# Reordered weight splits, key and query halves and first exponentials in the attention stage of a two-layer encoder trunk (fp32 matmuls in three fp32r products)

## The chip, the cores and the metric

One core of one Trainium2 chip. The metric is the device time of one execution in microseconds (us). Before the change it is 1071.61 us, the median of 3 runs (1071.55 to 1072.2).

## The reference

512 tokens of width 1024 pass two layers, each followed by a SwiGLU feed-forward part. Layer 0 is a gated linear recurrence; layer 1, which the change touches, is attention over a window of two chunks of 64 tokens, with 16 query heads that share 2 key/value heads, a learned sink per head and a linear distance bias:

```python
def swa_sink_attention(hn, w_q, sinks, w_o, k, v):
    q = (hn @ w_q).reshape(B, nc, CHUNK, N_KV_HEADS, GROUP, HEAD_DIM)
    s = jnp.einsum('bcqkgd,bcwkd->bckgqw', q, kw).astype(jnp.float32) * (HEAD_DIM ** -0.5)
    s = jnp.where(valid, s + alibi[None, None], NEG_INF)
    m = jnp.maximum(jnp.max(s, axis=-1, keepdims=True), sink)
    p = jnp.exp(s - m)
    p = p / (jnp.sum(p, axis=-1, keepdims=True) + jnp.exp(sink - m))
    o = jnp.einsum('bckgqw,bcwkd->bcqkgd', p.astype(vw.dtype), vw)
    return o.reshape(B, S, N_Q_HEADS * HEAD_DIM) @ w_o
```

All of it is in float32, and the output is (1, 512, 1024).

## The kernel before

**Halves.** Each float32 operand of a matmul is split into a high half (a copy rounded to fp32r) and a low half (the operand less its high half). A product is three matmuls: high by high, low by high, high by low. A weight tile of 128 x 1024 is split by `split_hi(t)` on ScalarE (line 836, one cast) and by `split_lo(t)` on VectorE (line 1382, one subtraction). Both keep a strict order of tiles.

**Slots.** The high and low halves of tile `t` lie in slot `t % 4` of `w_hi` and `w_lo`. `split_hi(t)` therefore waits until TensorE has counted tile `t - 4` as done. The first two tiles of the attention stage, `T_KV` and `T_KV + 1`, have places of their own (`early_kv_hi`, `early_kv_lo`), and the wait of the tiles four later is on them nevertheless:

```python
                elif t >= 4:
                    act.wait_ge(tiles_done, upto(t - 4))
```

**Numbers of tiles.** `T_KV` holds the keys' weights, `T_KV + 1` those of the queries of head pair 0, `T_V = T_KV + 2` those of the values, `T_KV + 3` those of head pair 1, and `T_Q + m` with `T_Q = T_KV + 2` those of pair m from 2 on. So `T_Q + 2` waits for the keys' tile, `T_Q + 3` for the tile of pair 0, `T_Q + 4` for the values' tile, `T_Q + 5` for the tile of pair 1. The raw weights of `T_Q + 2` to `T_Q + 7` have buffers of their own and are loaded long before.

**TensorE's order.** After the last token blocks of the feed-forward part (`boundary`), TensorE runs the keys' tile, pair 0's tile, a part of the values' tile, and then: `scores(0)` (line 2491), the rest of the values' tile, half of pair 1's columns, `turn_v` (line 2473, transposes of `v_diag`), the rest of pair 1's tile, two eighths of pair 2's tile, `scores(1)`, the rest of pair 2's tile, `turn_p(0)` (line 2519, transposes of the divided exponentials), `scores(2)`, five eighths of pair 3's tile, `turn_p(1)`, the rest, and `values(0)`. From there it repeats for pairs of pairs. Query columns are lines 2047 to 2049. `scores(m)` waits for the low half of q and, for m = 0, of k; `turn_v` waits for `v_diag`; `turn_p(m)` waits for both engines' parts of `divided(m)`, and from m = 1 on also for `p_low(m - 1)`.

**ScalarE's order around the change**, all by hand: `k_hi` (line 1267), `split_hi(T_Q+2)`, `q_high(0)` (line 1274), `split_hi(T_Q+3)`, a one-column `Exp` that brings the table of exponentials (line 1278), `v_diag` (line 1282, two copies), `split_hi(T_Q+4)`, `q_high(1)`, `exponentials(0)` (line 1294). Then for each pair m: `divided(m)` (line 1305, four multiplications of the group's head 1), `split_hi(T_Q+m+5)`, `exponentials(m+1)` and `p_high(m)` (line 1311); `p_high` comes behind the exponentials for m = 0, 2, 4.

**VectorE's order**: `k_lo` (line 1905), `q_low(0)` (line 1921), `split_lo(T_Q+2)`, `biased(0)` (line 1937, bias and row maximum), `row_max(0)` (lines 1949 and 1950), the halves of v for its first four chunks, `q_low(1)`, the halves of v for the rest, `biased(1)`, `divided(0)` (lines 1955, 1956 and 1960), `row_max(1)`, `q_both(2)` (lines 1914 and 1916: both halves of q, in two parts of 256 tokens), `split_lo(T_Q+3)`, `divided(1)`, `p_low(0)` (line 1965), `biased(2)` and so on.

SyncE issues the loads and GpSimd the bias tables (`alibi`); neither has an instruction in the change. `tiles_done`, `w_hi_ready` and `w_lo_ready` count upwards, and `upto(t)` gives the count that stands for tile t.

Of the kernel before, what the change touches and what calls it, by code (L numbers as in the profile page):

```python
# [29 lines left out]
T_Q = T_KV + 2  # L30
Q_TILE = [T_KV + 1, T_KV + 3] + [T_Q + m for m in range(2, DC)]
T_O = T_Q + DC
# [43 lines left out]
PAIRS_H = HEADS // 2  # L76
# [63 lines left out]
def chunk_of(t):  # L140

    return 0 if t < T_GU[1] else 1


def upto(t):

    return sum(pair_of_seven(i) is None and chunk_place(i) is None for i in range(t + 1))
# [50 lines left out]
def trunk(nc, x, a_w_in, a_conv_w, a_conv_b, a_w_rg, a_b_rg, a_w_ig, a_b_ig, a_lam, a_w_out,  # L198
# [137 lines left out]
    with ExitStack() as ctx:  # L336
# [237 lines left out]
        s_ready = sem("s_ready")  # L574
# [229 lines left out]
        def _(act):  # L804

            def split_hi(t):

                if t >= T_END:
                    return
                if is_gate_tile(t):  # L810
                    which = t % 8 - R_TILE
                    act.wait_ge(ri_landed[which], 96 * (t // 8 + 1))
                elif own_raw(t) is not None:
                    act.wait_ge(own_landed[own_raw(t)], 16)
                else:
                    act.wait_ge(raw_landed[t % 4], raw_count(t))
                if early_place(t) is not None:
                    if t < T_KV:
                        act.wait_ge(ylo_ready, RC)
                    elif t < T_GU[1]:  # L820
                        act.wait_ge(hidlo_ready, plain_row(0, C0 - 1) + 1)
                        act.wait_ge(unit_done, unit(0, 4))
                    else:
                        act.wait_ge(o_ready, PAIRS_H)
                elif t >= 4 and pair_of_seven(t - 4) is not None:
                    f = pair_of_seven(t - 4)[0]
                    act.wait_ge([p2_done, p6_done, p3_done, p5_done][t % 4], SEVEN * (f + 1))
                elif t >= 4 and chunk_place(t - 4) is not None:
                    f, i = chunk_of(t), t % 4
                    act.wait_ge(unit_done, unit(f, 4, 2) if i == 0 else unit(f, 5, i - 1))  # L830
                elif t >= 4:
                    act.wait_ge(tiles_done, upto(t - 4))
                if is_gate_tile(t):
                    nc.scalar.copy(w_hi[:, t % 4, 0:RI_COLS], ri_raw[:, t % 8 - R_TILE, :]).then_inc(w_hi_ready, 1)
                else:
                    nc.scalar.copy(halves(t)[0], raw_of(t)).then_inc(w_hi_ready, 1)  # L836
# [425 lines left out]
            boundary(1)  # L1262


            act.wait_ge(tiles_done, upto(T_KV))
            act.wait_ge(kpad_ready, 1)
            nc.scalar.mul(k_hi[:, CHUNK:], bank(0), HD ** -0.5).then_inc(khi_ready, 1)
            split_hi(T_Q + 2)

            def q_high(m):  # L1270
                act.wait_ge(tiles_done, upto(Q_TILE[m]))
                if m >= 2:
                    act.wait_ge(s_ready, 2 * (m - 2) + 2)
                nc.scalar.copy(q_hi[:, m % 2, :], bank(Q_BANK[m])).then_inc(qhi_ready, 2)

            q_high(0)
            split_hi(T_Q + 3)
            nc.scalar.activation(std[:, 35:36], eps[:, 0:1], ACT.Exp)
            act.wait_ge(tiles_done, upto(T_V))
            for g in range(2):  # L1280
                head = slice(HD * g, HD * g + HD)
                ins = nc.scalar.copy(v_diag[head, :, g, :], ps[head, 2, :].rearrange("p (c n) -> p c n", n=CHUNK))
            ins.then_inc(vdiag_ready, 1)
            split_hi(T_Q + 4)
            q_high(1)

            def exponentials(m, js):
                if js[0] == 0:
# [19 lines left out]
            def p_high(m, odd):  # L1308

                act.wait_ge(pt_ready, 2 * m + odd + 1)  # L1310
                nc.scalar.copy(p_hi[:, odd, :, m % 2, :], turned_p(odd)).then_inc(phi_ready, 1)

            def o_high(u, half):
                act.wait_ge(o_ready, 2 * u + 2 - half)
                nc.scalar.copy(o_hi[:, 2 * u:2 * u + 2, half * HS:half * HS + HS], two_outputs(half)).then_inc(ohi_ready, 1)

            for m in range(-1, PAIRS_H):
                if m >= 2 and m % 2 == 0:
                    o_high(m // 2 - 1, 1)
                if m >= 0:  # L1320
                    divided(m)
                if m >= 2 and m % 2 == 0:
                    o_high(m // 2 - 1, 0)
                if m >= 0 and T_Q + m + 5 < T_O + 4:
                    split_hi(T_Q + m + 5)
                even = m in (0, 2, 4)
                if m >= 0 and not even:
                    p_high(m, 0)
                    p_high(m, 1)
                if m + 1 < PAIRS_H:  # L1330
                    exponentials(m + 1, [0, 1])
                if m + 1 < PAIRS_H:
                    exponentials(m + 1, [2, 3])
                if even:
                    p_high(m, 0)
                    p_high(m, 1)
            o_high(PAIRS_H // 2 - 1, 1)
            o_high(PAIRS_H // 2 - 1, 0)

# [22 lines left out]
        def _(dve):  # L1362
# [7 lines left out]
            def split_lo(t):  # L1370

                if t >= T_END:
                    return
                dve.wait_ge(w_hi_ready, upto(t))
                if t == 1:
                    dve.wait_ge(w_lo_ready, 1)
                if is_gate_tile(t):
                    v.tensor_tensor(w_lo[:, t % 4, 0:RI_COLS], ri_raw[:, t % 8 - R_TILE, :],
                                    w_hi[:, t % 4, 0:RI_COLS].bitcast(F32), ALU.subtract).then_inc(w_lo_ready, 1)
                else:  # L1380
                    hi, lo = halves(t)
                    v.tensor_tensor(lo, raw_of(t), hi.bitcast(F32), ALU.subtract).then_inc(w_lo_ready, 1)  # L1382
# [225 lines left out]
            def ffn(f):  # L1608
# [287 lines left out]
                for k in range(C0 + CK, FC - LAST_K):  # L1896
# [4 lines left out]
            boundary(1)  # L1901


            dve.wait_ge(khi_ready, 1)
            v.scalar_tensor_tensor(out=k_lo[:, CHUNK:], in0=bank(0), scalar=HD ** -0.5, in1=k_hi[:, CHUNK:].bitcast(F32),
                                   op0=ALU.mult, op1=ALU.subtract).then_inc(klo_ready, 1)
            def q_both(m, parts):
                dve.wait_ge(tiles_done, upto(Q_TILE[m]))
                dve.wait_ge(s_ready, 2 * (m - 2) + 2)
                dve.wait_ge(qhi_ready, 2 * m)  # L1910
                n = S // parts
                for part in range(parts):
                    tok = slice(part * n, part * n + n)
                    v.tensor_copy(q_hi[:, m % 2, tok], bank(Q_BANK[m])[:, tok]).then_inc(qhi_ready, 2 // parts)
                    dve.wait_ge(qhi_ready, 2 * m + (part + 1) * 2 // parts)
                    v.tensor_tensor(q_lo[:, m % 2, tok], bank(Q_BANK[m])[:, tok], q_hi[:, m % 2, tok].bitcast(F32),
                                    ALU.subtract).then_inc(qlo_ready, 2 // parts)
# [4 lines left out]
                    .then_inc(qlo_ready, 2)  # L1922

            q_low(0)
            split_lo(T_Q + 2)

            def biased(m, pair):

# [49 lines left out]
            for half in range(2):  # L1978
                dve.wait_ge(v_turned, half + 1)
                v.tensor_copy(v_hi[:, 4 * half:4 * half + 4, :], turned_v(half)).then_inc(vhi_ready, 1)  # L1980
                dve.wait_ge(vhi_ready, half + 1)
                v.tensor_tensor(v_lo[:, 4 * half:4 * half + 4, :], turned_v(half),
                                v_hi[:, 4 * half:4 * half + 4, :].bitcast(F32), ALU.subtract).then_inc(v_ready, 1)
                if half == 0:
                    q_low(1)
            biased(1, 0)
            biased(1, 1)

            for m in range(PAIRS_H):
                if m not in (1, 3, 5):  # L1990
                    divided(m)
                if m >= 2 and m % 2 == 0:
                    o_low(m // 2 - 1, 1)
                if m == 0:
                    row_max(1)
                elif m + 1 < PAIRS_H:
                    biased(m + 1, 0)
                    biased(m + 1, 1)
                    if 0 < m < PAIRS_H - 2:
                        row_max(m + 1)  # L2000
                if m >= 2 and m % 2 == 0:
                    o_low(m // 2 - 1, 0)
                if m + 2 == PAIRS_H:
                    split_lo(T_O + 3)
                if m in (0, 2, 4):
                    if m > 0:
                        split_lo(T_Q + 2 + 3 * m // 2)
                    q_both(m + 2, 2)
                    split_lo(T_Q + 3 + 3 * m // 2)
                    divided(m + 1)  # L2010
                p_low(m, 0)
                p_low(m, 1)
                if m + 2 == PAIRS_H:
                    row_max(m + 1)
                if m in (1, 3, 5):
                    split_lo(T_Q + 4 + 3 * (m // 2))
                    q_both(m + 2, 1)
# [616 lines left out]
```

## Time and profile before

| | |
|---|---|
| median of 3 runs | 1071.61 us (1071.55 to 1072.2) |
| the profiled execution, its own time | 1071.88 us |
| its span, first to last instruction | 1070.1 us |
| granted TensorE clock, mean | 1.000 |
| VectorE busy | 858.9 us (80%) |
| ScalarE busy | 618.9 us (58%) |
| GpSimd busy | 52.3 us (5%) |
| stretch 590 to 690 us: PE, DVE, ACT busy | 99.11, 74.87, 67.47 us |
| DMA, mean over the span | 110 GB/s |

The profile is of one execution. In its page, "busy" counts the engine's instructions alone, and matmuls overlap, so that TensorE's busy time has no gap even where each matmul starts before the last one ends. The timeline lists instructions in order of time: the start in us from the beginning of the span, the duration in us, engine, line, operation, what it writes and reads, and how many were merged. Where the engine stood idle before one, the idle time and what ended it stand in brackets. Times in the attention stage lie between 590 and 690 us.

### The profile page before, as it was taken

Reading aid. Unit: us, or ns where it says so; the run is one execution under the profiler, and the core shown is the slowest. Engines: PE = TensorE matmul, PEld = TensorE weight load, DVE = VectorE, ACT = ScalarE, POOL = GpSimd, SP = SyncE. Lnnn points to the kernel's source line nnn. Section 1 sums busy time; section 2 is a strip of 40 time slices with the busy share of each in tenths; the row PEclk is TensorE's granted clock in tenths of the full one; section 3 lists DMA queues with packets and bytes.
Section 4 is the critical chain, followed back from the end, with each engine's and each line's share of the span. In section 5 each row is a group of like instructions: output and inputs, shape, how many; then the busy total and the mean of one; then the engine's idle time right before and its main releaser. Section 6 shows DMA issues by size and latency. Waiting matters only on the chain.

```text
span 1070.1 us, 17761 instructions
## 1 busy us (share of the span) xinstructions
PE 1059.6 (99%) x6817; PEld 953.7 (89%) x6817; DVE 858.9 (80%) x1310; ACT 618.9 (58%) x1127; POOL 52.3 (5%) x86
## 2 busy tenths in 40 slices
PE   8999999999999999999999999999999999999997
PEld 7887887889999999998888988889999999998886
DVE  5878987688888888889877589568888888889874
ACT  6376574555466666656556587555455555556553
POOL 1000000000112222100010100000000000000000
PEclk9999999999999999999999999999999999999999
DMA  6332233242346556462234201152234334352211
GB/s 210 99 109 70 79 110 119 79 118 73 119 135 188 155 171 194 132 228 89 79 99 153 65 2 40 45 152 64 90 105 119 96 103 119 92 201 102 79 40 79
DMA packets 137142, 117.74 MB, mean 110 GB/s; under 512 B 8305, under 2 KB 123105, under 8 KB 137058
## 3 DMA queue, kind: packets, MB, share of 16 engines
q1 hardware_dynamic: 133600, 106.12, 32.1%
q0 software_dynamic: 3456, 10.49, 2.9%
q8 instruction: 54, 0.88, 0.3%
q14 instruction: 30, 0.25, 0.1%
q10 hardware_dynamic: 2, 0.00, 0.0%
HBM read 109.25 MB, written 7.34 MB: 109 GB/s over the span
## 4 chain that ended last, share of the span: by engine, by line
PE 97%; DVE 1%; ACT 1%; issue 0%; DMA 0%; DVEq 0%; ACTq 0%
PE ps L2389 12%; PE ps L2387 12%; PE ps L2385 12%; PE ps L2047 8%; PE ps L2048 8%; PE ps L2049 8%; PE ps L2067 7%; PE ps L2073 7%; PE ps L2069 7%; PE ps L2103 4%; PE ps L2101 4%; PE ps L2102 4%; PE ps L2316 1%; PE ps L2080 1%; PE ps L2491 1%; PE ps L2519 1%
## 5 line engine op out<-in xcount | busy, mean ns | idle before, releaser
L2385 PE MATMUL ps<-t_hi,w_hi 128*128 128x256 f32 x608 | 172.1, 283 | 0.0
L2387 PE MATMUL ps<-t_lo,w_hi 128*128 128x256 f32 x608 | 172.1, 283 | 0.0
L2389 PE MATMUL ps<-t_hi,w_lo 128*128 128x256 f32 x608 | 172.1, 283 | 0.0
L2047 PE MATMUL ps<-x_hi,w_hi 128*128 128x512 f32 (+1 forms) x384 | 137.1, 357 | 0.3 <-DVE w_lo L1382 0.2
L2048 PE MATMUL ps<-x_lo,w_hi 128*128 128x512 f32 (+1 forms) x384 | 135.1, 352 | 0.0
L2049 PE MATMUL ps<-x_hi,w_lo 128*128 128x512 f32 (+1 forms) x384 | 135.0, 352 | 0.0
L1382 DVE TENSOR_TENSOR w_lo<-raw,w_hi 128x1024 fp32r<-128x1024 f32 x73 | 89.0, 1223 | 54.2 <-ACT w_hi L836 53.9
L2389 PE MATMUL ps<-x_hi,w_lo 128*128 128x256 f32 x456 | 129.0, 283 | 0.0
L2387 PE MATMUL ps<-x_lo,w_hi 128*128 128x256 f32 x456 | 129.0, 283 | 0.0
L2385 PE MATMUL ps<-x_hi,w_hi 128*128 128x256 f32 x456 | 129.0, 283 | 0.0
L2385 PEld LDWEIGHTS ps<-t_hi,w_hi 128*128 128x128 f32 x608 | 116.7, 192 | 0.0
L2387 PEld LDWEIGHTS ps<-t_lo,w_hi 128*128 128x128 f32 x608 | 116.7, 192 | 0.0
L2389 PEld LDWEIGHTS ps<-t_hi,w_lo 128*128 128x128 f32 x608 | 116.7, 192 | 0.0
L836 ACT CAST w_hi<-raw 128x1024 fp32r<-128x1024 f32 x74 | 76.9, 1045 | 50.0 <-PE ps L2073 29.4
L2385 PEld LDWEIGHTS ps<-x_hi,w_hi 128*128 128x128 f32 x456 | 87.5, 192 | 0.2
L2387 PEld LDWEIGHTS ps<-x_lo,w_hi 128*128 128x128 f32 x456 | 87.5, 192 | 0.2
L2389 PEld LDWEIGHTS ps<-x_hi,w_lo 128*128 128x128 f32 x456 | 87.5, 192 | 0.0
L2047 PEld LDWEIGHTS ps<-x_hi,w_hi 128*128 128x128 f32 x384 | 72.6, 189 | 11.8 <-issue 1.1
L2049 PEld LDWEIGHTS ps<-x_hi,w_lo 128*128 128x128 f32 x384 | 72.6, 189 | 9.9
L2048 PEld LDWEIGHTS ps<-x_lo,w_hi 128*128 128x128 f32 x384 | 72.6, 189 | 9.1
L1676 DVE TENSOR_TENSOR w_lo<-work,w_hi 128x1024 fp32r<-128x1024 f32 x38 | 46.5, 1224 | 25.9 <-ACT w_hi L1043 25.9
L1043 ACT CAST w_hi<-work 128x1024 fp32r<-128x1024 f32 x38 | 39.8, 1048 | 46.1 <-PE ps L2389 37.0
(288 smaller groups left out, 2587.5 us busy)
## 6 DMA issues: line engine op xcount, KB each, us to landing
raw<-in_ffn_w_gu SPq DMA_DIRECT2D x88, 512.0 KB, 4.8
raw<-in_ffn_w_down SPq DMA_DIRECT2D x28, 512.0 KB, 4.2
raw<-in_a_w_in SPq DMA_DIRECT2D x24, 512.0 KB, 3.9
raw<-in_a_w_out SPq DMA_DIRECT2D x12, 512.0 KB, 3.9
scaled_kv_q<-part POOLq DMA_DIRECT2D x20, 256.0 KB, 3.8
part<-in_b_w_q POOLq DMA_DIRECT2D x32, 128.0 KB, 2.8
xr<-in_ffn_w_down SPq DMA_DIRECT2D x8, 512.0 KB, 7.7
raw<-in_b_w_o SPq DMA_DIRECT2D x16, 256.0 KB, 4.0
```

The costliest lines, as they stand in the source:

```text
L836: nc.scalar.copy(halves(t)[0], raw_of(t)).then_inc(w_hi_ready, 1)
L1382: v.tensor_tensor(lo, raw_of(t), hi.bitcast(F32), ALU.subtract).then_inc(w_lo_ready, 1)
L1676: v.tensor_tensor(w_lo[:, 1, :], work[:, 0, :], w_hi[:, 1, :].bitcast(F32), ALU.subtract).then_inc(lo_s, 1)
L2047: nc.tensor.matmul(out_ps, hi_w, hi_x, start=first, stop=False)
L2048: nc.tensor.matmul(out_ps, hi_w, lo_x, start=False, stop=False)
L2049: return nc.tensor.matmul(out_ps, lo_w, hi_x, start=False, stop=final)
L2067: nc.tensor.matmul(bank(2 * tok + half), hi, w_hi[:, t % 4, n], start=first, stop=False, skip_group_check=True)
L2069: nc.tensor.matmul(bank(2 * tok + half), hi, w_lo[:, t % 4, n], start=False, stop=False, skip_group_check=True)
L2073: ins = nc.tensor.matmul(bank(2 * tok + half), lo, w_hi[:, t % 4, n], start=False, stop=final, skip_group_check=True)
L2385: nc.tensor.matmul(ps[:, b, 0:HS], w_hi[:, slot, cols], hi, start=start, stop=False, skip_group_check=True)
L2387: nc.tensor.matmul(ps[:, b, 0:HS], w_hi[:, slot, cols], lo, start=False, stop=False, skip_group_check=True)
L2389: ins = nc.tensor.matmul(ps[:, b, 0:HS], w_lo[:, slot, cols], hi, start=False, stop=j == DC // 2 - 1, skip_group_check=True)
```

## The change

On ScalarE, `split_hi(T_Q+2)` goes ahead of `k_hi`, `split_hi(T_Q+3)` ahead of `q_high(0)`, and `split_hi(T_Q+4)` ahead of the one-column `Exp` and of `v_diag`. `q_high(1)` is gone: VectorE makes both halves of pair 1's queries, in two parts of 256 tokens. So `exponentials(0)` follows `v_diag`. `split_hi(T_Q+5)` moves from ahead of `exponentials(1)` to behind `p_high(0)`. On VectorE, `split_lo(T_Q+2)` goes ahead of `k_lo`, `split_lo(T_Q+3)` comes from behind `q_both(2)` to ahead of `q_low(0)`, and `row_max(1)` comes ahead of `divided(0)`. TensorE's program is the same.

```diff
@@ ScalarE
+            split_hi(T_Q + 2)
             act.wait_ge(tiles_done, upto(T_KV))
             act.wait_ge(kpad_ready, 1)
             nc.scalar.mul(k_hi[:, CHUNK:], bank(0), HD ** -0.5).then_inc(khi_ready, 1)
-            split_hi(T_Q + 2)
+            split_hi(T_Q + 3)
...
             q_high(0)
-            split_hi(T_Q + 3)
+            split_hi(T_Q + 4)
             nc.scalar.activation(std[:, 35:36], eps[:, 0:1], ACT.Exp)
             act.wait_ge(tiles_done, upto(T_V))
...
             ins.then_inc(vdiag_ready, 1)
-            split_hi(T_Q + 4)
-            q_high(1)
...
-                if m >= 0 and T_Q + m + 5 < T_O + 4:
+                if m > 0 and T_Q + m + 5 < T_O + 4:
                     split_hi(T_Q + m + 5)
...
                 if even:
                     p_high(m, 0)
                     p_high(m, 1)
+                if m == 0:
+                    split_hi(T_Q + 5)
@@ VectorE
+            split_lo(T_Q + 2)
             dve.wait_ge(khi_ready, 1)
...
                                    op0=ALU.mult, op1=ALU.subtract).then_inc(klo_ready, 1)
+            split_lo(T_Q + 3)
+
             def q_both(m, parts):
                 dve.wait_ge(tiles_done, upto(Q_TILE[m]))
-                dve.wait_ge(s_ready, 2 * (m - 2) + 2)
+                if m >= 2:
+                    dve.wait_ge(s_ready, 2 * (m - 2) + 2)
...
             q_low(0)
-            split_lo(T_Q + 2)
...
                 if half == 0:
-                    q_low(1)
+                    q_both(1, 2)
             biased(1, 0)
             biased(1, 1)
+            row_max(1)
...
-                if m == 0:
-                    row_max(1)
-                elif m + 1 < PAIRS_H:
+                if 0 < m < PAIRS_H - 1:
                     biased(m + 1, 0)
                     biased(m + 1, 1)
...
                     q_both(m + 2, 2)
-                    split_lo(T_Q + 3 + 3 * m // 2)
+                    if m > 0:
+                        split_lo(T_Q + 3 + 3 * m // 2)
                     divided(m + 1)
```

## Rows read from the trace of the kernel before

**Rows 1.** The page: TensorE's busy time, its granted clock by slices, the chain, ScalarE's splits.

```profile
PE 1059.6 (99%) x6817; PEld 953.7 (89%) x6817; DVE 858.9 (80%) x1310; ACT 618.9 (58%) x1127; POOL 52.3 (5%) x86
...
PEclk9999999999999999999999999999999999999999
...
PE 97%; DVE 1%; ACT 1%; issue 0%; DMA 0%; DVEq 0%; ACTq 0%
...
L836 ACT CAST w_hi<-raw 128x1024 fp32r<-128x1024 f32 x74 | 76.9, 1045 | 50.0 <-PE ps L2073 29.4
```

**Rows 2.** Waits of TensorE, whole kernel: what waited, us in total, times, longest.

```profile
PE ps L2244 <- DMA gain_row<-in_mix_pre: 2.8, 1, 2.8
```

**Rows 3.** Timeline of TensorE, 604 to 627 us.

```profile
604.84 0.33 PE L2491 MATMUL ps<-k_hi,q_hi 64*128 64x128 f32 x2
...
607.40 0.28 PE L2049 MATMUL ps<-x_hi,w_lo 128*128 128x256 f32 x1
...
608.96 1.08 PE L2473 MATMUL ps<-ident,v_diag 128*128 128x128 f32 x8
...
611.19 0.28 PE L2049 MATMUL ps<-x_hi,w_lo 128*128 128x256 f32 x1
...
613.09 0.33 PE L2491 MATMUL ps<-k_hi,q_hi 64*128 64x128 f32 x2 [0.23 <-DVE q_lo L1921]
...
618.90 1.31 PE L2519 MATMUL ps<-ident,s_sb 64*128 64x64 f32 x10
...
621.87 0.50 PE L2047 MATMUL ps<-x_hi,w_hi 128*128 128x512 f32 x1 [0.22 <-DVE w_lo L1382]
...
626.05 1.34 PE L2519 MATMUL ps<-ident,s_sb 64*128 64x64 f32 x11 [0.44 <-DVE p_lo L1965]
```

**Rows 4.** Timeline of ScalarE, 600 to 607.8 us.

```profile
600.27 0.60 ACT L1267 ACTIVATE k_hi<-ps 128x512 fp32r<-128x512 f32 x1 [4.73 <-PE ps L2049]
...
603.20 0.59 ACT L1274 CAST q_hi<-ps 128x512 fp32r<-128x512 f32 x1 [1.41 <-PE ps L2049]
603.68 1.05 ACT L836 CAST w_hi<-raw_q 128x1024 fp32r<-128x1024 f32 x1
604.75 1.28 ACT L1278 ACT_TABLE_LOAD   x1
606.05 0.20 ACT L1278 ACTIVATE std<-eps 128x1 f32<-128x1 f32 x1
607.72 1.17 ACT L1282 COPY v_diag<-ps 64x512 f32<-64x512 f32 x2 [1.47 <-PE ps L2049]
```

**Rows 5.** Timeline of VectorE, 603 to 621 us.

```profile
603.89 0.69 DVE L1921 TENSOR_TENSOR q_lo<-ps,q_hi 128x512 fp32r<-128x512 f32 x1 [2.30 <-ACT q_hi L1274]
604.50 1.21 DVE L1382 TENSOR_TENSOR w_lo<-raw_q,w_hi 128x1024 fp32r<-128x1024 f32 x1
...
612.25 0.69 DVE L1921 TENSOR_TENSOR q_lo<-ps,q_hi 128x512 fp32r<-128x512 f32 x1 [1.19 <-ACT q_hi L1274]
...
614.18 0.34 DVE L1937 CUSTOM_DVE_ANT_0 s_sb<-ps,alibi,sinks 128x128 f32<-128x128 f32 x1
...
616.75 0.16 DVE L1955 TENSOR_TENSOR sm<-sm 128x8 f32<-128x8 f32 x1
...
619.01 0.42 DVE L1914 CAST q_hi<-ps 128x256 fp32r<-128x256 f32 x1 [0.63 <-PE ps L2049]
...
620.60 1.22 DVE L1382 TENSOR_TENSOR w_lo<-raw_q,w_hi 128x1024 fp32r<-128x1024 f32 x1
```

**Rows 6.** Timeline of ScalarE, 617 to 624 us.

```profile
617.18 1.45 ACT L1305 ACTIVATE s_sb<-s_sb,sm 128x128 f32<-128x128 f32 x4 [1.52 <-DVE sm L1956]
...
619.47 0.40 ACT L1294 ACTIVATE s_sb<-s_sb,sm 128x128 f32<-128x128 f32 x1
...
622.98 1.04 ACT L1311 CAST p_hi<-ps 128x512 fp32r<-128x512 f32 x2
623.92 1.45 ACT L1305 ACTIVATE s_sb<-s_sb,sm 128x128 f32<-128x128 f32 x4
```

## The prediction

> **What bounds the kernel now.** I read the page first. TensorE is busy for 1059.6 us of a span of 1070.1 us, and the chain that ended last is 97% TensorE [rows 1]. So a change of order on ScalarE or VectorE can take away only time in which TensorE stands still, and costs what it makes TensorE stand still. The waits of TensorE come next. The longest, 2.8 us, lies at the very start and waits for a DMA [rows 2]. In the attention stage TensorE's timeline shows three idle gaps: 0.23 us before scores(1), for pair 1's q_lo; 0.22 us before pair 3's columns, for w_lo of tile T_Q+3; 0.44 us before turn_p(1), for p_lo [rows 3]. These 0.89 us are all that the change could win here. All three are in the part of the stage that it reorders.
>
> The timelines of the other two engines come last, for what each wait of the new order would release and when. The reader is to see that ScalarE is idle for 4.73 us before k_hi and 1.41 us before q_high(0), and that TensorE ends both idle times [rows 4]. An instruction put ahead of one of these can use the idle time only if its own wait ends sooner. That is the question on which the change turns.
>
> **When the moved splits may start.** split_hi(t) waits for tile t-4 to be done. T_Q+2 waits for the keys' tile, which is exactly what k_hi waits for. T_Q+3 waits for pair 0's tile, exactly what q_high(0) waits for. T_Q+4 waits for the values' tile, exactly what v_diag waits for. So none of the three moves into the idle time: each starts at the moment at which the urgent instruction behind it could have started, and that instruction comes a split later. The page has such waits of splits on TensorE in plenty: 29.4 of the 50.0 us idle before line 836 [rows 1].
>
> Durations that I use. A split on ScalarE is 1.05 us. Chained instructions of ScalarE start 0.10 us before the last one's end (1.04 us long, 0.94 us to the next) [rows 6], those of VectorE 0.08 us (0.69 long, 0.61 to the next) [rows 5]. So a split costs ScalarE 0.95 and VectorE 1.13 us. A hand-over from ScalarE to VectorE is 0.10 us (603.79 to 603.89), from VectorE to TensorE 0.15 us (612.94 to 613.09), from TensorE to ScalarE 0.04 us (607.68 to 607.72) [rows 3 to 5].
>
> **Part 1, T_Q+2 around the keys.** split_hi starts at 600.27 in k_hi's place, k_hi at 601.22, ending at 601.82 (0.60 long) [rows 4]. VectorE has w_hi at 601.42, splits until 602.63, and makes k_lo from 602.55 to about 603.24, if it takes the 0.69 us of the q_lo of its size [rows 5]. scores(0) starts at 604.84 [rows 3]. Hidden, by 1.6 us; this cover is needed.
>
> **Part 2, T_Q+3 around pair 0's queries.** Pair 0's tile releases ScalarE at 603.20 [rows 4]. The split runs to 604.25, q_high(0) from 604.15 to 604.74. VectorE now has split_lo(T_Q+3) ahead of q_low(0): from 604.35, next instruction 1.13 us on, at 605.48; q_lo ends 0.69 us later, at 606.17. TensorE starts scores(0) at 606.32 in place of 604.84, where it had no wait. Cost: 1.48 us. Queued behind it are the rest of the values' tile and all that follows.
>
> **Part 3, T_Q+4 and the table ahead of v_diag.** The last matmul of the values' tile is at 607.40 and lasts 0.28 us [rows 3]; 1.48 us later it ends at 609.16, and ScalarE starts the split at 609.20. Behind it come the table of exponentials, 1.07 us after the cast's start, and the one-column Exp 1.30 us after that [rows 4]. Before, both lay in the wait for the values' tile and cost nothing; this cover is gone. Load at 610.27, Exp at 611.57, v_diag at 611.67, its two copies 1.17 us: 612.84. turn_v starts at 612.99. TensorE would be there at 608.96 + 1.48 = 610.44. Cost: 2.55 us, of which 0.95 is the split and the most of the rest the table.
>
> The table load is weighed against the notes. In the trace the load's row is 1.28 us, and the Exp starts 0.02 us behind its end [rows 4].
> The Trainium skill (ScalarE: Activation LUTs, What ACT_TABLE_LOAD costs) gives 1283 ns for the load and a drain of about 1380 ns with it, 2.66 us in all; the trace agrees on the first and shows no such gap behind it, and by the page the sum would be some 1.4 us more.
>
> **Part 4, pair 1's queries on VectorE.** Pair 1's tile is done 611.19 + 0.28 - 608.96 = 2.51 us after turn_v starts [rows 3]: 615.50. q_both(1) starts at 615.54 and takes 1.59 us (619.01 to 620.60) [rows 5], until 617.13. Its low halves are made by tokens, so scores(1), due 3.90 us after turn_v (4.13 less the old gap of 0.23) at 616.89, need not wait for its first part; the second is ready near 617.2, and scores(1) asks for it only in its middle. The gap of 0.23 us goes. But VectorE has 0.98 us more of work here (1.59 against 0.61). The two v halves take 1.32 us (612.25 to 614.18 less 0.61): biased(1) starts at 618.45. It takes 2.57 us (614.18 to 616.75), the moved row_max(1) some 0.2 (an estimate: two instructions the size of the 0.16 us one of line 1955) [rows 5], so divided(0) begins at 621.22. ScalarE's part follows 0.43 us later (616.75 to 617.18) and lasts 1.45 us [rows 5, 6]: 623.10. turn_p(0) can start at 623.25. TensorE is due there at 612.99 + 3.90 + 5.81 (613.09 to 618.90) = 622.70 [rows 3]. Cost: 0.55 us.
>
> **Part 5, the first exponentials and T_Q+5.** exponentials(0) start near 612.8, take about the 3.5 us of pair 1's (619.47 to 622.98) [rows 6] and are over at 616.3, five microseconds before VectorE comes to divided(0). So their being early brings nothing. exponentials(1) start at 623.00, p_high(0) 3.51 us later at 626.51, split_hi(T_Q+5) at 627.45, and only then divided(1), from 628.40 to 629.85. turn_p(1) starts at 630.00. TensorE is due 6.49 us after turn_p(0) (7.15 less the gaps of 0.22 and 0.44, both gone) [rows 3], at 629.74. Cost: 0.26 us. The w_lo of T_Q+3 and T_Q+2 are long ready.
>
> turn_p(1) is then at 630.00 against 626.05 [rows 3], 3.95 us late; as a sum, 1.48 + 2.55 - 0.23 + 0.55 - 0.22 - 0.44 + 0.26. The other two engines are 3.5 us late (exponentials(1) at 623.00 against 619.47 [rows 6]), less than TensorE, and from here on every order is the old one, with no gap of TensorE's that a slack larger by 0.4 us could open. No DMA and no queue of SyncE or GpSimd is moved. The forecast is 4.0 us more. The profiled execution's own time of 1071.88 us becomes 1075.9 us; it stood 0.27 us above the median, so the median becomes 1075.6 us.
>
> Unknowns: the seven or so hand-overs, each between 0.04 and 0.15 us in the rows, give 0.5 us either way; that parts 4 and 5 cost nothing or twice as much gives 0.8 us either way. This case's own range is 1074.7 to 1076.5.
>
> **Rivals.**
> A, the splits find their count reached and run in the idle time. Were the waits of T_Q+2 to T_Q+4 already over when ScalarE comes to them, the first two would lie in the 4.73 us before k_hi and the third behind q_high(0), where a split lies now. q_lo, k_lo and v_diag would be on time and the old gaps would close: 1071.61 - 0.89 = 1070.7 us, not slower. It decides as soon as T_Q+3's wait ends more than 1.5 us before 603.20. For it: the slots of T_Q+2 and T_Q+3 are not used by the two tiles that are waited for, so nothing in the data asks for these waits. Against it: the code waits for the count all the same. Chance 0.08.
>
> B, the table comes earlier. If the load is placed ahead of the split's wait, it is hidden and v_diag starts at 610.15, ends at 611.32, turn_v starts at 611.47: 1.5 us less, 1074.1 us. Against it: the load is now right before its Exp, with Exp's line [rows 4]. Chance 0.08.
>
> C, the table holds ScalarE longer than its row. In the old order 1.47 us of waiting lay behind the Exp [rows 4], so the trace bounds what is hidden there by that: 1.47 us more, 1077.1 us; below, nothing more. Chance 0.07.
> The Trainium skill's figure of 2.66 us for a switch (same page and section) would make it 1.38 us more, about 1077.0 us.
>
> D, the clock falls. TensorE's idle time of 2.55 us (part 3) is followed by matmuls at 1.2 GHz in place of 2.4 GHz. If that took in the 3.90 us up to scores(1), they would last twice as long: 1079.5 us. Against it: the granted clock is full in every slice, the first one too, whose idle time is 2.8 us [rows 1, 2]. Chance 0.03.
> The Trainium skill (TensorE: Matmul & The Clock Gate, What you observe) has the clock at half until the engine has been active for a while; the first slice of this trace does not show it.
>
> **How the numbers follow.** My case has 0.74, A 0.08, B 0.08, C 0.07, D 0.03. The range of 1073.6 to 1077.1 us takes in my case with its own range, B and C, and leaves out A, D and a tail. A measurement of this kernel can tell about 0.2%, 2.1 us, from no change. A is within that, with a tail of smaller costs than I sum: same 0.12. Faster by over 0.2% would need more than the gaps hold: 0.02. Slower: 0.86.
>
> **What would show it.** Right: k_hi near 601.2 us; w_hi of T_Q+3 at 603.2 and q_hi behind it; TensorE's timeline with a gap of about 1.4 us before scores(0), released by q_lo, and one of about 2.5 us before turn_v, released by v_diag, with the table load between the cast and v_diag; smaller gaps before turn_p(0) and turn_p(1), released by ScalarE's line for divided. Wrong: k_hi still at 600.27 with w_hi casts ahead of it in the idle time (A); a table load at about 605 us (B); more than 0.1 us between the Exp and v_diag's start (C); a PEclk digit below 9 (D).

## The result and the profile after

The changed kernel takes 1077.11 us (median of 5 runs, 1076.01 to 1077.41) against 1071.76 us (median of 5, 1071.55 to 1072.2): 5.35 us more, a ratio of 1.0047 with a 95% interval of 1.0032 to 1.0061. Slower, as forecast; the forecast was 1075.6 us, and the measured median lies at the upper edge of the range, 1077.1 us, and above the range of my own case, which ended at 1076.5 us. The profiled execution took 1076.49 us, with a span of 1074.7 us and a mean granted clock of 0.997.

TensorE's busy time and the chain, on the page of the changed kernel:

```profile
PE 1061.2 (99%) x6817; PEld 955.1 (89%) x6817; DVE 859.9 (80%) x1313; ACT 618.6 (58%) x1126; POOL 52.5 (5%) x86
...
PEclk9999999999999999999999999999999999999999
...
PE 97%; ACT 1%; DVE 1%; issue 0%; DMA 0%; DVEq 0%; ACTq 0%
```

The waits of TensorE, whole changed kernel (total, times, longest):

```profile
PE ps L2248 <- DMA gain_row<-in_mix_pre: 2.8, 1, 2.8
PE ps L2256 <- DVE work L1406: 1.4, 2, 0.9
PE ps L2477 <- ACT v_diag L1283: 1.4, 1, 1.4
PE ps L2495 <- DVE q_lo L1926: 1.3, 1, 1.3
PE ps L2523 <- DVE s_sb L1964: 0.6, 1, 0.6
PE ps L2523 <- ACT s_sb L1304: 0.5, 1, 0.5
```

The three gaps of before [rows 3] are gone, and four others have come: before scores(0) for q_lo, before turn_v for v_diag, and before turn_p(0) and turn_p(1) for the divided exponentials. The first two lines are the start of the kernel and are as before. The view names VectorE (line 1964) for the gap before turn_p(0), which ends at 623.71 us, but VectorE's part had long been done by then (at 623.22 us); ScalarE's part ended at 623.62 us, so the wait was for ScalarE there too:

```profile
622.17 1.05 DVE L1964 TENSOR_SCALAR s_sb<-s_sb,sm 128x128 f32<-128x128 f32 x4
```

```profile
622.17 1.45 ACT L1304 ACTIVATE s_sb<-s_sb,sm 128x128 f32<-128x128 f32 x4 [5.16 <-DVE sm L1960]
```

ScalarE's timeline of the changed kernel, 600 to 613 us:

```profile
600.31 1.05 ACT L836 CAST w_hi<-raw_q 128x1024 fp32r<-128x1024 f32 x1 [4.79 <-PE ps L2053]
601.26 0.59 ACT L1268 ACTIVATE k_hi<-ps 128x512 fp32r<-128x512 f32 x1
603.19 1.05 ACT L836 CAST w_hi<-raw_q 128x1024 fp32r<-128x1024 f32 x1 [1.34 <-PE ps L2053]
604.14 0.58 ACT L1275 CAST q_hi<-ps 128x512 fp32r<-128x512 f32 x1
609.75 1.04 ACT L836 CAST w_hi<-raw_q 128x1024 fp32r<-128x1024 f32 x1 [5.03 <-PE ps L2053]
610.81 1.28 ACT L1279 ACT_TABLE_LOAD   x1
612.10 0.20 ACT L1279 ACTIVATE std<-eps 128x1 f32<-128x1 f32 x1
612.21 1.16 ACT L1283 COPY v_diag<-ps 64x512 f32<-64x512 f32 x2
```

Against [rows 4] the reader is to see that the idle time of 4.7 us is still there: each moved cast has taken the place of the instruction that it was put ahead of, released by the same matmul. The table load, which was in a wait, now stands between the cast and v_diag.

TensorE's timeline of the changed kernel at the places of [rows 3]:

```profile
606.24 0.33 PE L2495 MATMUL ps<-k_hi,q_hi 64*128 64x128 f32 x2 [1.35 <-DVE q_lo L1926]
...
608.09 0.28 PE L2053 MATMUL ps<-x_hi,w_lo 128*128 128x256 f32 x1
608.21 0.37 PE L2051 MATMUL ps<-x_hi,w_hi 128*128 128x256 f32 x1
608.38 0.42 PE L2052 MATMUL ps<-x_lo,w_hi 128*128 128x256 f32 x1
608.60 0.42 PE L2053 MATMUL ps<-x_hi,w_lo 128*128 128x256 f32 x1
...
611.59 0.32 PE L2052 MATMUL ps<-x_lo,w_hi 128*128 128x256 f32 x1
611.75 0.28 PE L2053 MATMUL ps<-x_hi,w_lo 128*128 128x256 f32 x1
613.42 1.09 PE L2477 MATMUL ps<-ident,v_diag 128*128 128x128 f32 x8 [1.40 <-ACT v_diag L1283]
...
623.71 1.22 PE L2523 MATMUL ps<-ident,s_sb 64*128 64x64 f32 x9 [0.55 <-DVE s_sb L1964]
...
630.58 1.34 PE L2523 MATMUL ps<-ident,s_sb 64*128 64x64 f32 x11 [0.54 <-ACT s_sb L1304]
```

Against the kernel before, scores(0) is 1.40 us late, turn_v 4.46, turn_p(0) 4.81 and turn_p(1) 4.53 us; the spans differ by 4.6 us, so nearly all of the loss in this execution lies before turn_p(1). The medians differ by more, 5.35 us. Between 608.2 and 611.6 us the same 128x256 matmuls start 0.21 us apart instead of 0.12. The view by stretches says why; its column behind the engines is the granted clock:

```profile
604.00:608.00 4.00, 2.65 (x34) 2.38 (x33) 2.63 (x7) 0.72 (x2) 0.00 (x0) 1.00 0.01 4
608.00:610.00 2.00, 2.00 (x12) 2.00 (x12) 1.97 (x14) 0.25 (x1) 0.00 (x0) 0.56 0.00 0
610.00:612.00 2.00, 2.00 (x11) 1.82 (x9) 0.13 (x2) 1.98 (x2) 0.00 (x0) 0.58 0.00 0
612.00:614.00 2.00, 0.60 (x6) 0.58 (x6) 0.00 (x0) 1.95 (x7) 0.00 (x0) 1.00 0.00 0
```

The clock was at 1.2 GHz for most of 608 to 612 us, behind the first new gap. That was to be settled by experiment.

### The profile page after: what moved, and what is told of

It reads as the page before. It is cut to its first block, busy times and chain, and to the rows that moved or that the text cites. A ratio compares the mean times of both kernels' runs of the same rounds, so it can differ in the third digit from the quotient of the medians.

```text
span 1074.7 us, 17762 instructions
## 1 busy us (share of the span) xinstructions
PE 1061.2 (99%) x6817; PEld 955.1 (89%) x6817; DVE 859.9 (80%) x1313; ACT 618.6 (58%) x1126; POOL 52.5 (5%) x86
## 4 chain that ended last, share of the span: by engine, by line
PE 97%; ACT 1%; DVE 1%; issue 0%; DMA 0%; DVEq 0%; ACTq 0%
PE ps L2393 12%; PE ps L2391 12%; PE ps L2389 12%; PE ps L2051 8%; PE ps L2053 8%; PE ps L2052 8%; PE ps L2071 7%; PE ps L2073 7%; PE ps L2077 7%; PE ps L2106 4%; PE ps L2107 4%; PE ps L2105 4%; PE ps L2320 1%; PE ps L2084 1%; PE ps L2495 1%; PE ps L2523 1%
```

## The experiments

All are compared with runs of the kernel before on the same chip: 1071.61 us in the first four, 1071.77 us in the next four, 1071.60 us in the last two.

**undo_q.** The query part taken back:

```diff
-            split_hi(T_Q + 3)
             q_high(0)
+            split_hi(T_Q + 3)
             split_hi(T_Q + 4)
...
-            split_lo(T_Q + 3)
...
             q_low(0)
+            split_lo(T_Q + 3)
```

> The changed kernel with tile T_Q+3 split behind pair 0's query halves on both engines; T_Q+4 and the table still ahead of v_diag. My sum: scores(0) has no wait and starts near 604.8 us; v_diag ends near 611.4, so turn_v waits some 2.3 us; with the later gaps of the changed kernel the time is 2.5 us above the kernel before. If idle time of TensorE brings its clock down (the rival), this gap is longer than the 1.35 us one that stood ahead of the fall in the changed kernel: a mean clock below 1.000 and up to 1.5 us more, 4.0 us above. If the query part costs nothing, no change against the changed kernel (5 us above).

1075.32 us (1074.46 to 1076.17; ratio 1.0035, 1.0022 to 1.0048), 3.7 us above. The gap before scores(0) is gone; turn_v waits 2.3 us. The longest wait of TensorE in the stage, and three stretches of 2 us (the granted clock is the number behind POOL's busy time):

```profile
PE ps L2477 <- ACT v_diag L1283: 2.3, 1, 2.3
```

```profile
610.00:612.00 2.00, 0.88 (x9) 0.89 (x9) 0.19 (x1) 1.96 (x8) 0.00 (x0) 1.00 0.00 0
612.00:614.00 2.00, 2.00 (x12) 2.00 (x11) 1.20 (x2) 2.00 (x10) 0.00 (x0) 0.53 0.00 0
614.00:616.00 2.00, 2.00 (x9) 1.72 (x9) 1.18 (x3) 0.69 (x5) 0.00 (x0) 0.62 0.00 0
```

Here the clock fell later, behind the gap before turn_v. The time lies between the sum alone (2.5 us) and the sum with a full fall (4.0 us).

**undo_v.** T_Q+4 behind v_diag again:

```diff
             q_high(0)
-            split_hi(T_Q + 4)
             nc.scalar.activation(std[:, 35:36], eps[:, 0:1], ACT.Exp)
...
             ins.then_inc(vdiag_ready, 1)
+            split_hi(T_Q + 4)
```

> The changed kernel with tile T_Q+4 split behind v_diag, so that the table load is again in the wait for the values' tile; T_Q+3 still ahead of pair 0's query halves. My sum: scores(0) 1.4 us late as in the changed kernel, turn_v with no gap, 1.5 us above the kernel before. By the clock rival the fall behind the gap before scores(0) stays and is no longer hidden by the wait for v_diag: mean clock 0.997 and up to 1.5 us more, 3.0 us above.

1073.56 us (1.0019, 1.0010 to 1.0029). Eight of ten runs lie at 1072.93 to 1073.59 us, with mean clocks of 0.999 to 1.000: 1.9 us above, where the sum gave 1.5. Two, at 1075.70 and 1076.90 us, have 0.998. The profile is of the first of these two:

```profile
608.00:610.00 2.00, 2.00 (x19) 1.90 (x17) 1.98 (x13) 0.00 (x0) 0.00 (x0) 0.67 0.03 8
610.00:612.00 2.00, 2.00 (x11) 2.00 (x11) 0.92 (x7) 1.15 (x2) 0.00 (x0) 0.50 0.00 0
```

So this execution has the fall behind a gap of 1.35 us. It is 2.2 us above the eight: its scores(0) starts at 607.06 us, 0.82 us later than in the changed kernel's profile, from waits at the kernel's start, and the rest is about the price of the fall. The eight have neither its time nor its clock, so the fall does not come each time. That the run of 1076.90 us had it too is not shown: the kernel before, which has no such gap, also has a mean clock of 0.998 in four of its 65 runs beside these experiments, none above 1072.1 us, and one run of 1073.84 us at 0.999.

**table_first.** Only the table load ahead of the split:

```diff
-            split_hi(T_Q + 4)
             nc.scalar.activation(std[:, 35:36], eps[:, 0:1], ACT.Exp)
+            split_hi(T_Q + 4)
```

> The changed kernel with the one-column Exp, and so the table load, ahead of the split of T_Q+4; nothing else. If the load is the larger part of v_diag's delay, v_diag ends 1.4 us earlier and the time is 1.4 us below the changed kernel, 3.6 to 4.0 us above the kernel before. If another wait holds v_diag, no change.

1074.54 us (1074.02 to 1075.15; 1.0029, 1.0018 to 1.0040): 2.9 us above, where the changed kernel is 5.35 above and I had expected 3.6 to 4.0. The saving of 2.4 us is more than the 1.4 us of the load; it fits the sum of 4.0 us less the load, with no fall; the mean clock is 0.999 in five of its seven runs and 0.998 in the two slowest. Its profile is of the fastest run, 1074.02 us. In it the gap before turn_v is 0.83 us, and no stretch from 604 to 640 us has a clock below 1.00, although the gap of 1.35 us before scores(0) is there:

```profile
610.99 1.09 PE L2477 MATMUL ps<-ident,v_diag 128*128 128x128 f32 x8 [0.83 <-ACT v_diag L1283]
```

**fill.** The changed kernel with matmuls of no use in its two longest gaps; their results are overwritten, and the output is the same:

```diff
+            for i in range(11):
+                nc.tensor.matmul(ps[:, 4, 0:HS], early_kv_hi[:, 1, 0:P], x_hi[:, 0, 0:HS], start=True, stop=True)
             scores(0)
...
+            for i in range(20):
+                nc.tensor.matmul(ps[:, 0, 0:HS], early_kv_hi[:, 1, 0:P], x_hi[:, 0, 0:HS], start=True, stop=True)
             turn_v()
```

> The changed kernel with 11 matmuls of no use (128x256, their result overwritten) ahead of scores(0) and 20 ahead of turn_v, in TensorE's two longest gaps; no wait is changed, the output is the same. If TensorE's idle time brings its clock down, the mean clock is 1.000 again, the columns behind scores(0) have 0.12 us from start to start and not 0.21, the runs lie closer together, and the time is 0.5 to 1.3 us below the changed kernel, 4.0 us above the kernel before, which is my sum alone. If the clock has nothing to do with the gaps, the time is the changed kernel's or more.

1075.78 us (1075.49 to 1076.01; 1.0039, 1.0024 to 1.0054): 4.2 us above. TensorE does more and the kernel is 1.2 us nearer to the kernel before than the changed one. The two intervals overlap, but four of the changed kernel's five runs (1076.49 to 1077.41 us) lie above all four of fill, and the fifth equals fill's highest. In fill's profile the clock is 1.00 in every stretch of the stage, and TensorE's timeline has work where the gaps were:

```profile
604.83 1.48 PE L2561 MATMUL ps<-x_hi,early_kv_hi 128*128 128x256 f32 x11
606.33 0.33 PE L2495 MATMUL ps<-k_hi,q_hi 64*128 64x128 f32 x2
...
610.47 2.56 PE L2566 MATMUL ps<-x_hi,early_kv_hi 128*128 128x256 f32 x20
612.96 1.09 PE L2477 MATMUL ps<-ident,v_diag 128*128 128x128 f32 x8
```

```profile
608.00:610.00 2.00, 2.00 (x18) 2.00 (x19) 1.97 (x13) 0.72 (x1) 0.00 (x0) 1.00 0.00 0
```

scores(0) and turn_v are where my sum had them (606.33 against 606.32, 612.96 against 612.99). The last matmul ahead of them starts 0.1 us later here than in the changed kernel's profile (604.71 and 604.61), which is not part of the change.

**undo_both.** undo_q and undo_v together.

> The changed kernel with T_Q+3 behind pair 0's query halves and T_Q+4 behind v_diag. What is left of the change is T_Q+2 ahead of the keys' halves, pair 1's queries on VectorE, the early exponentials, and T_Q+5 behind p_high(0). My sum: the old gaps go (-0.9 us), gaps of 0.55 us ahead of turn_p(0) and turn_p(1) come: within 0.3 us of the kernel before, clock as before. If the later parts cost more than their gaps show, over 0.5 us above.

1071.69 us (1.0000, 0.9991 to 1.0009). Only the 0.6 and 0.5 us gaps before turn_p(0) and turn_p(1) are left in the stage, in place of the three of before. Parts 1, 4 and 5 together cost nothing that can be measured.

**lift.** The changed kernel with an earlier condition for the splits of T_Q+2 and T_Q+3, whose slots the tiles four back never used:

```diff
+                elif T_Q + 2 <= t < T_Q + 4:
+                    act.wait_ge(tiles_done, upto(t - 8))
                 elif t >= 4:
                     act.wait_ge(tiles_done, upto(t - 4))
```

> The changed kernel in which the splits of T_Q+2 and T_Q+3 wait for the last tile that used their slot (eight tiles back), not for the tile four back, which lies elsewhere. Theory of the waits: split_hi(T_Q+2) runs in the idle time before k_hi (near 595.6 us), k_hi is at 600.3, split_hi(T_Q+3) lies between k_hi and q_hi, and scores(0) has no gap; the gap before turn_v stays at 2.3 us: as undo_q, 2.5 us above the kernel before and up to 1.5 more where the clock falls. If not the waits but the order alone delays q_hi, the gap of 1.35 us before scores(0) stays.

1075.37 us (1074.18 to 1077.79; 1.0040, 1.0025 to 1.0055), as undo_q; one of its four runs, at 1077.79 us, lies 2.1 us above the other three, and no trace says why. ScalarE's timeline of lift:

```profile
595.09 1.05 ACT L838 CAST w_hi<-raw_q 128x1024 fp32r<-128x1024 f32 x1
599.93 0.60 ACT L1270 ACTIVATE k_hi<-ps 128x512 fp32r<-128x512 f32 x1 [3.79 <-PE ps L2055]
600.42 1.04 ACT L838 CAST w_hi<-raw_q 128x1024 fp32r<-128x1024 f32 x1
602.86 0.59 ACT L1277 CAST q_hi<-ps 128x512 fp32r<-128x512 f32 x1 [1.41 <-PE ps L2055]
```

With the same order and another wait, the split of T_Q+2 lies in the idle time, that of T_Q+3 between k_hi and q_hi, and q_hi is released by TensorE alone. It is the wait, not the order, that made part 2 cost 1.4 us. For T_Q+4 this was not tried: its slot is the one that the values' tile does use, so that its wait is needed.

lift's profile also shows what the clock adds. TensorE's timeline is that of undo_q until turn_v, behind the same gap of 2.33 us, but the clock stays at 1.00. undo_q, and lift below it:

```profile
611.12 1.09 PE L2477 MATMUL ps<-ident,v_diag 128*128 128x128 f32 x8 [2.33 <-ACT v_diag L1283]
...
616.48 0.33 PE L2495 MATMUL ps<-k_hi,q_hi 64*128 64x128 f32 x2
```

```profile
611.11 1.10 PE L2479 MATMUL ps<-ident,v_diag 128*128 128x128 f32 x8 [2.33 <-ACT v_diag L1285]
...
614.95 0.33 PE L2497 MATMUL ps<-k_hi,q_hi 64*128 64x128 f32 x2
```

```profile
612.00:614.00 2.00, 2.00 (x17) 1.91 (x16) 1.52 (x3) 2.00 (x10) 0.00 (x0) 1.00 0.00 0
```

scores(1), the second row of each, comes 1.53 us later with the fall. The gap before turn_p(0) takes part of that back: turn_p(0) is at 622.52 us in undo_q and 621.40 us in lift, 1.12 us later, and the two spans differ by 1.1 us.

**lift_v.** lift, and T_Q+4 behind v_diag.

> As lift, and T_Q+4 split behind v_diag. Theory: no gap before scores(0) nor turn_v, 0.55 us each before turn_p(0) and turn_p(1): within 0.3 us of the kernel before, as undo_both, with w_hi of T_Q+2 in idle time. Rival: the 0.55 us gaps grow, because VectorE has pair 1's queries and both splits, over 0.5 us above.

1071.88 us (1.0001, 0.9992 to 1.0010), as undo_both; the gaps before turn_p(0) and turn_p(1) did not grow.

**best.** lift_v, and the order that early exponentials allow:

```diff
+            divided(0)
             biased(1, 0)
             biased(1, 1)
             row_max(1)
...
-                if m not in (1, 3, 5):
+                if m not in (0, 1, 3, 5):
                     divided(m)
...
-                if m > 0 and T_Q + m + 5 < T_O + 4:
+                if m >= 0 and T_Q + m + 5 < T_O + 4:
                     split_hi(T_Q + m + 5)
...
-                if m == 0:
-                    split_hi(T_Q + 5)
```

> As lift_v, and with VectorE's divided(0) ahead of biased(1), which the early exponentials allow, and split_hi(T_Q+5) back ahead of exponentials(1). My sum: divided(0) begins near 614.4 us, ScalarE's part ends by 616.3, so turn_p(0) has no gap; exponentials(1) start near 618.6, 0.8 us earlier than in the kernel before, so p_low(0) is done before TensorE needs it: no gap in the stage over 0.1 us, 0.9 us below the kernel before. Rival: biased(1) is now so late that a gap comes ahead of turn_p(1) or scores(2), and the time is the kernel before's.

1070.97 us (1070.67 to 1071.59, 11 runs), 0.8 us below the kernel before; the ratio is 0.9993 with an interval of 0.9984 to 1.0002, so that the gain is not clear of the noise by itself. Its median is near the 0.9 us of the sum, but not by the sum's way: of TensorE's waits in the stage one is left, where I had expected none over 0.1 us, so that the waits account for about 0.5 us (0.89 less 0.37), which is also what the profiled executions differ by (1071.43 against 1071.88 us). The rest of the 0.8 us is not explained. The wait that is left:

```profile
PE ps L2524 <- DVE p_lo L1969: 0.4, 1, 0.4
```

**undo_v_fill and undo_q_fill.** undo_v with the 11 matmuls before scores(0), undo_q with the 20 before turn_v.

> undo_v with 11 matmuls of no use in the gap of 1.35 us before scores(0). undo_v had eight runs at 1072.9 to 1073.6 us and two at 1075.7 and 1076.9 with a mean clock of 0.998. If the two are the clock's answer to that gap, none comes here: all runs at 1072.9 to 1073.8 us, 1.5 to 1.9 above the kernel before. If the fall has another cause, runs of 1075 to 1077 us are seen here too, some one in five.

1073.13 us (1072.79 to 1073.60, 11 runs; 1.0014, 1.0005 to 1.0023). No run of 1075 us or more, where undo_v had two in ten. That fits the expectation and does not prove it: if the gap made no difference, two such runs among 21 would both fall to undo_v about one time in five.

> undo_q with 20 matmuls of no use in the gap of 2.3 us before turn_v. undo_q lay at 1074.5 to 1076.2 us with a clock of 0.997 to 0.999. If the gap brings the clock down in most executions, this one has 0.999 to 1.000 in all of them, lies within 0.6 us of itself, and is 2.5 us above the kernel before, which is the sum without the clock, so 1074.2 us. If not, it is as undo_q, 3.7 us above.

1074.20 us (1073.81 to 1074.77, 11 runs; 1.0024, 1.0015 to 1.0033): 2.6 us above, all clocks 0.999 or 1.000. The unfilled undo_q was 1.1 us slower in the median, and four of its five runs lie above all eleven of these.

## Why the prediction was right, and what it missed

**The moved splits cannot start early.** Right, and it is the cause of the loss: the three casts start at 600.31, 603.19 and 609.75 us, each released by the matmul that released the instruction behind it. lift shows it from the other side for the first two.

**Part 1, nothing.** Right: k_lo ends at 603.21 us, 3.0 us before scores(0), and undo_both, which keeps the part, is at the kernel before.

**Part 2, 1.48 us.** Right: scores(0) came at 606.24 us for 606.32, 1.40 us late. Alone (undo_v_fill, with parts 1, 4 and 5) 1.5 us.

**Part 3, 2.55 us.** Right in mechanism and size: with the clock held up, turn_v came at 612.96 us for 612.99. Alone (undo_q_fill) 2.6 us. The load's share was right too: its row is 1.28 us, the Exp follows 0.01 us behind its end, and v_diag 0.11 us after the Exp's start. So rival C, and with it the 2.66 us that the Trainium skill (ScalarE: Activation LUTs, What ACT_TABLE_LOAD costs) gives for a switch with its drain, does not hold here: no trace of this case has more than 1.3 us between the load's start and the next instruction. Rival B fell as well: the load stayed right before its Exp.

**Parts 4 and 5, 0.55 and 0.26 us for three old gaps of 0.89.** Right to 0.2 us: from turn_v to turn_p(1) the changed kernel takes 17.16 us, forecast 17.01, before 17.09. One by one, the gap before turn_p(0) was 0.55 us, as forecast, and the one before turn_p(1) 0.54 us, twice the forecast: counted from turn_p(0), TensorE was there 0.16 us sooner than summed (6.33 us for 6.49), and it could start 0.12 us later (6.87 us for 6.75). The early exponentials brought nothing, as said, because VectorE's divided(0) still stood behind biased(1); with that turned round (best) one gap of 0.37 us is left in the stage. The forecast of that experiment missed one thing: divided(1) still waits for exponentials(1) and holds p_low(0).

**The sum of 4.0 us.** fill, the changed kernel without idle time in its two large gaps, measured 4.2 us. So the mechanism and the sum were right, and 1.2 us is missing up to 5.35 us. It goes when the gaps are filled, and what the traces show in its place is a fall of the clock, rival D, to which I gave a chance of 0.03. What the prediction had wrong is the reading of the clock: I took full digits in the page's row of 40 slices and one idle time at the kernel's start as evidence against a fall, and held the sum and the fall for alternatives. They add. The row could not have shown it: a slice is 27 us, and in the changed kernel it is still all nines, while the stretches of 2 us show the fall. My sign "a digit below 9" missed it.

D was off in place and price too. It looked behind the gap of part 3; in the profile the fall stands behind that of part 2, the shorter one. And it had the fall cost 3.9 us. It cost about 1.4 us of TensorE's time (15 intervals of matmuls from 608.38 to 611.59 take 3.21 us, at 0.12 each they would take 1.80), of which some 0.9 us fell into the wait for v_diag that was to come anyway: turn_v was 0.46 us later than in fill, and the profiled executions differ by 0.5 us (1076.49 and 1076.01). undo_q and lift, with one gap of 2.33 us and a fall in the first only, differ by 1.1 us. The medians of the changed kernel and fill differ by 1.3 us, so that other executions lost more to it; their traces were not taken, and how the rest divides stays open. A fall behind the gap before turn_v, as in undo_q, would be hidden less, but whether they had one is not shown. The Trainium skill (TensorE: Matmul & The Clock Gate, What's actually happening) has the clock at one of two levels, set by the engine's activity; the trace agrees, with 0.50 in the stretch from 610 to 612 us of undo_v.

**The range.** That it reaches to the measured 1077.11 us is luck. My own case ended at 1076.5 us; the last 0.6 us stood there for rival C, the longer hold of the table, which the rows refute, and D, which did come, was left out of the range.

## What to carry to other kernels

Before an instruction is put into an idle time, read what it waits for: if the same event ends the idle time, the move does not fill it but delays what was there. On an engine that is 99% busy, a gap costs its length and then possibly again through the clock (here about 1 us on top of a gap of 2.3 us, in some executions), so in weighing an order count gaps of over a microsecond for more than their sum, and look at the clock in short stretches rather than in the page's slices. A table load belongs into a wait that is there anyway.

## What the runs showed of the hardware that was not expected

TensorE's granted clock fell to 1.2 GHz behind gaps as short as 1.35 us (the changed kernel and undo_v), but not in every execution: the profile of table_first has the same gap of 1.35 us and no fall, and of two profiles with a gap of 2.33 us undo_q has the fall and lift has none. In undo_v two of ten runs were 2.1 and 3.3 us above the median; the profiled one of them has the fall, and it also waited 5.1 us at the kernel's start, where the kernel before waited 4.2. Matmuls of no use in the gaps took the fall away in every profile taken: 1077.11 us became 1075.78 us with 31 matmuls added, and undo_q's 1075.32 us became 1074.20 us with 20; its runs spread over 1.7 us, filled over 1.0 us. A mean clock over the whole execution tells little of this: 0.998 stands in runs with a fall and in runs of the kernel before; 0.997 was seen only in the changed kernel, undo_q and lift, the three with a fall or a gap of 2.3 us. What exactly decides whether a gap brings the fall was not tried.
